# Reordering the opening of a macaron block: norm vectors first on a queue, weight pieces on two queues, squares in their own place, and chunks of 4, 4, 3, 3, 4, 4

### What does this kernel compute?

```python
x = x + 0.5 * swiglu_ffn(rmsnorm(x, ffn1_norm), ffn1_w_gate, ffn1_w_up, ffn1_w_down)
# rmsnorm(x, g) = x * rsqrt(mean(x*x) + EPS) * g
# swiglu_ffn(h, wg, wu, wd) = (silu(h @ wg) * (h @ wu)) @ wd
# D_MODEL = 1024 (8 tiles of 128), D_FF = 2816 (22 tiles of 128)
```

### What does the change do?

The norm vectors are loaded first on ScalarE's queue instead of on GpSimd's. The last two of tile 0's four weight pieces go from SyncE's queue to ScalarE's. The squares of the opening get eight places of their own (`squares1`), are formed up to two steps later in ScalarE's order, and are added in four wider steps rather than seven. The product that makes the mean is issued in the middle of tile 1's gate instead of before tile 1, so that the PSUM banks of tiles 1 to 3 are assigned anew. The chunks become 4, 4, 3, 3, 4 and 4 tiles, and three parts of the down projection (before: of chunks of 2) are begun early for chunks of 3.

```diff
-CHUNKS = (4, 2, 4, 4, 4, 4)
+CHUNKS = (4, 4, 3, 3, 4, 4)
...
+N_FIRST_SUMS = 4
...
         if _i < PLAIN:
-            BANK_USES += [("gate", _i)] * 2 + [("up", _i)] * 2
+            BANK_USES += [("gate", _i)] * 2
+            if _i == 1:
+
+                BANK_USES += BANK_USES[-8:-4]
+            B_UP.append(len(BANK_USES))
+            BANK_USES += [("up", _i)] * 2
             if _i == 0:
                 BANK_USES += [("mean", 0)] * 2
+            elif _i == 1:
+
+                BANK_USES += BANK_USES[-8:-6]
...
+    if len(BANK_USES) % 2:
+
+        BANK_USES.append(BANK_USES[-8])
...
+        with ExitStack() as opening:
+            alloc("h_first", [P, 2 * KT * TOKENS], F32, opening)
+            squares1 = alloc("squares1", [P, KT, TOKENS], F32, opening)
...
             for i in range(4):
-                sp.dma_start(flat(staged(0, 3 + i, 1)), w_slabs[0][:, i * GRANULE:(i + 1) * GRANULE]).then_inc(
-                    first_landed[i] if i < 3 else load_landed[0], 16)
+                if i < 2:
+                    sp.dma_start(flat(staged(0, 3 + i, 1)), w_slabs[0][:, i * GRANULE:(i + 1) * GRANULE]).then_inc(
+                        first_landed[i], 16)
                 d = 2 * i + 1
                 sp.dma_start(x_t[:, d], x_in[d]).then_inc(x_loaded[d], 16)
...
-            pool.dma_start(vec[:, 0:V_TAPS], vecs[:, 0:V_TAPS]).then_inc(vec_loaded, 16)
...
-            statistics(0, lambda h: pair(B_TILE[0] + 4)[:, h]).then_inc(mean_ready, 1)
-
             def plain_tile(i):
                 for w, done in enumerate((gate_ready, up_ready)):
-                    b = B_TILE[i] + 2 * w
+                    b = B_UP[i] if w else B_TILE[i]
                     wait_bank(b)
                     for k in range(KT):
+                        if i == 1 and w == 0 and k == 4:
+                            statistics(0, lambda h: pair(B_TILE[0] + 4)[:, h]).then_inc(mean_ready, 1)
...
             def early(n):
-                return 3 if n == 2 else 2
+                return 3 if n == 3 else 2
...
+            act.dma_start(vec[:, 0:V_TAPS], vecs[:, 0:V_TAPS]).then_inc(vec_loaded, 16)
             act.dma_start(x_t[:, 0], x_in[0]).then_inc(x_loaded[0], 16)
...
             for d in range(2, KT, 2):
+                if d >= 4:
+                    i = d // 2
+                    act.dma_start(flat(staged(0, 3 + i, 1)), w_slabs[0][:, i * GRANULE:(i + 1) * GRANULE]).then_inc(
+                        first_landed[i] if i < 3 else load_landed[0], 16)
                 act.dma_start(x_t[:, d], x_in[d]).then_inc(x_loaded[d], 16)
...
             def square(n, i):
-                if i >= 2:
-                    act.wait_ge(square_added if n else first_added, i - 1)
-                a.activation(squares2[:, i % 2], x_t[:, i], ACT.Square).then_inc(squared, 1)
+                if n and i >= 2:
+                    act.wait_ge(square_added, i - 1)
+                a.activation(squares2[:, i % 2] if n else squares1[:, i], x_t[:, i], ACT.Square).then_inc(squared, 1)
...
                              scale=vec[:, V_NORM1 + d:V_NORM1 + d + 1]).then_inc(prep_rounded, 1)
                 split_to(min(d + 2, 4))
+                if d >= 2:
+                    square(0, d - 2)
+            split_to(6)
+            for d in (KT - 2, KT - 1):
                 square(0, d)
             split_to(RING)
...
                 split_to(min(d + 2, 4))
-                if d == 1:
-                    dve.wait_ge(squared, 2)
-                    v.tensor_tensor(acc[:, :], squares2[:, 0], squares2[:, 1], ALU.add).then_inc(first_added, 2)
-                elif d:
-                    dve.wait_ge(squared, d + 1)
-                    dve.wait_ge(first_added, d)
-                    v.tensor_tensor(acc[:, :], acc[:, :], squares2[:, d % 2], ALU.add).then_inc(first_added, 1)
+                if d == 5:
+                    dve.wait_ge(squared, 4)
+                    v.tensor_tensor(squares1[:, 0:2], squares1[:, 0:2], squares1[:, 2:4], ALU.add).then_inc(first_added, 1)
+            split_to(6)
+            dve.wait_ge(squared, KT)
+            v.tensor_tensor(squares1[:, 4:6], squares1[:, 4:6], squares1[:, 6:8], ALU.add).then_inc(first_added, 1)
+            dve.wait_ge(first_added, 2)
+            v.tensor_tensor(squares1[:, 0:2], squares1[:, 0:2], squares1[:, 4:6], ALU.add).then_inc(first_added, 1)
+            dve.wait_ge(first_added, 3)
+            v.tensor_tensor(acc[:, :], squares1[:, 0], squares1[:, 1], ALU.add).then_inc(first_added, 1)
             split_to(RING)
```

More of the change, by code:

```diff
@@ L170 @@
 N_SLOPES = SLOTS * GROUPS
-BANK_USES, B_TILE, B_DOWN = [], [], []
+BANK_USES, B_TILE, B_UP, B_DOWN = [], [], [], []
 for _c, _n in enumerate(CHUNKS):
@@ L602, in statistics @@
                 pe.wait_ge(const_loaded, 16)
-                pe.wait_ge(square_added if n else first_added, KT)
+                if n:
+                    pe.wait_ge(square_added, KT)
+                else:
+                    pe.wait_ge(first_added, N_FIRST_SUMS)
                 for h in range(2):
@@ L680, in down_part @@
                     wait_bank(b)
+                    if BANK_USES[b - 8] != BANK_USES[b - 7]:
+                        wait_bank(b + 1)
                     pe.wait_ge(granule_split, g + 1)
@@ L1467, in _ @@
                 dve.wait_ge(gate_ready, i + 1)
-                if i == 0:
-                    dve.wait_ge(first_added, KT)
                 v.tensor_tensor(parts(gbuf), pair(B_TILE[i]), parts(rstd[:, :]), ALU.mult).then_inc(gate_scaled, 1)
@@ L1485, in _ @@
                 dve.wait_ge(gate_weighted, i + 1)
-                v.tensor_tensor(parts(hid), pair(B_TILE[i] + 2), parts(gbuf), ALU.mult).then_inc(hid_made, 1)
+                v.tensor_tensor(parts(hid), pair(B_UP[i]), parts(gbuf), ALU.mult).then_inc(hid_made, 1)
                 if i == 0:
```

### What did one profiled run look like?

One profiled execution on the slowest core, in us unless ns is written; L12 is line 12 of the kernel. 1 busy time (PEld: TensorE's weight loads), 2 busy tenths in 40 slices (PEclk: granted clock), 3 DMA queues, 4 the chain that ended last, 5 costly groups with the idle time before them and its releaser, 6 DMA issues.

```text
span 862.6 us, 12361 instructions; the slowest of 8 cores (859.0 to 862.6 us)
## 1 busy us (share of the span) xinstructions
PE 836.3 (97%) x4924; PEld 786.3 (91%) x4924; DVE 668.8 (78%) x968; ACT 398.4 (46%) x492; POOL 39.2 (5%) x36
## 2 busy tenths in 40 slices
PE   3999999999999999999999999999999999899997
PEld 3999999999999999999999989988997788888886
DVE  3989967877567757774776966967999986989886
ACT  4634333334133314431443244364233678698775
POOL 0000000000000000000000531100000003100000
PEclk9999999999999999999999999999999999999998
DMA  8220222214111411131123225456242576999993
GB/s 239 103 99 1 98 98 99 88 59 147 50 50 49 147 49 50 62 136 49 49 98 147 84 81 187 171 205 232 98 147 98 149 241 218 282 345 345 348 322 139
DMA packets 21257, 122.06 MB, mean 142 GB/s; under 512 B 2496, under 2 KB 2768, under 8 KB 9424
## 3 DMA queue, kind: packets, MB, share of 16 engines
q1 hardware_dynamic: 20448, 119.29, 40.1%
q10 hardware_dynamic: 576, 1.44, 0.5%
q0 software_dynamic: 176, 0.55, 0.2%
HBM read 120.74 MB, written 0.52 MB: 141 GB/s over the span
## 4 chain that ended last, share of the span: by engine, by line
PE 88%; DVE 5%; ACT 2%; DMA 2%; issue 1%; POOL 1%; SPq 1%; ACTq 0%; DVEq 0%
PE ps L563 11%; PE ps L564 11%; PE ps L565 11%; PE ps L652 9%; PE ps L651 9%; PE ps L648 9%; PE ps L593 8%; PE ps L595 8%; PE ps L597 8%; DVE w_lo L1409 3%; DMA raw<-w_slabs 2%; POOL y L543 1%; ACT w_hi L1104 1%; PE ps L617 1%; PE ps L839 1%
## 5 line engine op out<-in xcount | busy, mean ns | idle before, releaser
L1090 ACT ACTIVATE w_hi<-raw 128x1024 fp32r<-128x1024 f32 (+1 forms) x111 | 101.0, 916 | 164.0 <-PE ps L648 73.5
L1400 DVE TENSOR_TENSOR w_lo<-raw,w_hi 128x1024 fp32r<-128x1024 f32 (+1 forms) x111 | 115.6, 1048 | 43.7 <-ACT w_hi L1090 42.7
L1104 ACT ACTIVATE w_hi<-raw 128x1024 fp32r<-128x1024 f32 x98 | 102.6, 1057 | 87.0 <-PE ps L563 82.3
L1409 DVE TENSOR_TENSOR w_lo<-raw,w_hi 128x1024 fp32r<-128x1024 f32 x98 | 120.6, 1250 | 26.8 <-ACT w_hi L1104 26.5
L593 PE MATMUL ps<-f_hi,w_hi 128*128 128x352 f32 x352 | 113.1, 323 | 1.2 <-DVE f_lo L1538 1.2
L595 PE MATMUL ps<-f_lo,w_hi 128*128 128x352 f32 x352 | 113.3, 323 | 0.0
L651 PE MATMUL ps<-h_lo,w_hi 128*128 128x352 f32 x288 | 92.9, 322 | 0.0
L652 PE MATMUL ps<-h_hi,w_lo 128*128 128x352 f32 x288 | 92.9, 322 | 0.0
L648 PE MATMUL ps<-h_hi,w_hi 128*128 128x352 f32 x288 | 92.9, 322 | 0.0
L597 PE MATMUL ps<-f_hi,w_lo 128*128 128x352 f32 x352 | 84.8, 323 | 0.0
L563 PE MATMUL ps<-h_hi,w_hi 128*128 128x288 f32 (+2 forms) x224 | 72.5, 324 | 0.0
(11 more groups left out here) (217 smaller groups left out, 1749.1 us busy)
## 6 DMA issues: line engine op xcount, KB each, us to landing
raw<-w_slabs SPq DMA_DIRECT2D x64, 1024.0 KB, 5.1
raw<-w_slabs SPq DMA_DIRECT2D x18, 768.0 KB, 5.1
late_raw<-w_slabs SPq DMA_DIRECT2D x13, 1024.0 KB, 12.7
last_raw<-w_slabs SPq DMA_DIRECT2D x11, 1024.0 KB, 18.2
raw<-w_slabs SPq DMA_DIRECT2D x22, 256.0 KB, 3.5
later_raw<-w_slabs SPq DMA_DIRECT2D x4, 1024.0 KB, 19.4
x_t<-x_in ACTq DMA_DIRECT2D x4, 352.0 KB, 10.8
x_t<-x_in SPq DMA_DIRECT2D x4, 352.0 KB, 13.3
```

What stands on the lines that cost most here:

```text
L1104: a.activation(ring_slab(w_hi, s), raw_slab(s), ACT.Copy).then_inc(slab_rounded, 1)
L1400: v.tensor_tensor(ringed(w_lo, first, n, wide), staged(d, at, n, wide), ringed(w_hi, first, n, wide).bitcast(F32), ALU.subtract).then_inc( ...
L1409: v.tensor_tensor(ring_slab(w_lo, s), raw_slab(s), ring_slab(w_hi, s).bitcast(F32), ALU.subtract).then_inc(slab_split, 1)
```

### What were the times without the change?

| of the profiled execution | value |
| --- | --- |
| its own time | 864.4 us |
| span of its slowest core (core 2) | 862.6 us |
| TensorE (PE) busy | 836.3 us, 97% |
| VectorE (DVE) busy | 668.8 us, 78% |
| ScalarE (ACT) busy | 398.4 us, 46% |
| granted TensorE clock, the 8 cores | 0.997 to 0.999 |
| spans of the 8 cores | 859.0 to 862.6 us |

### What did the forecast say?

TensorE was taken to bound the kernel. From 864.5 us, 3.4 us for the opening and 1.2 us for the chunk of two's wait were subtracted, giving 859.9 us, 8 in 10 between 857.4 and 862.4.

### Did it help?

New time over old: 1.0039, so close to no change.

The changed kernel takes 867.75 us (median of 5 runs, 866.67 to 868.45) against 864.48 us before: a ratio of 1.0039, with a 95% interval of 1.0024 to 1.0053. It is slower by 3.3 us. The execution profiled took 867.75 us, with a span of 865.9 us on core 2; the execution before has 862.6 us there, so the two spans differ by the same 3.3 us.

A forecast was written before the change was run, and what follows sets the result against it.

The forecast's parts named there:

- the mean's product costs TensorE the same wherever it stands: Mean's product, moved into the middle of tile 1's gate: no change in TensorE's cost, so nothing for it in the sum.
- its way to the other side: Mean about 3.8 us later, delaying reciprocal and scaled tiles; TensorE waits at first down projection, near 866 us; slower 0.04.
- VectorE's idle 2.46 us: One idle stretch of VectorE, in which it could catch up after the later mean; otherwise TensorE waits.
- A second wait behind it, for loads held back: Behind the first down projection's wait, TensorE waits again with the loads held back; at 3 us each, near 866 us.
- the opening, 3.4 us gained: Up to tile 0's fourth step: steps 1, 2 and 3 back to back, step 3 near 18.7 us instead of 22.11.
- The first step: Step 0 of tile 0: norm vectors land before the first x and weight piece, so it starts near 9.3 us.
- the second: Step 1 of tile 0: starts near 14.8 us; ScalarE starts on its weight piece at 13.26 us, unchanged.
- the fourth piece: Tile 0's fourth weight piece: ScalarE gets it at 15 to 16 us instead of 19.88, with load balanced over two queues.
- the chunks: Chunks of three put six early down products, not three, before the last tile, so the 1.2 us wait should go.

### Why was the prediction wrong?

The main cause of the slower time is the later place of the mean's product. Issued in the middle of tile 1's gate, with nothing else changed, it made the kernel take 870.27 us instead of 864.54: TensorE waits 3.2 us for the last hidden rest (`f_lo`, what rounding leaves of the hidden values) of the first chunk and then, on most cores, runs at half clock. With the rest of the change kept and the product two steps earlier, that wait measured 1.3 us and the time 864.92 us instead of 867.75.

- **Failed: "the mean's product costs TensorE the same wherever it stands."** True of its own 1.2 us of TensorE, but the mean also starts VectorE's reciprocal and all that follows from it. It was issued four steps of 0.96 us later against TensorE's work. The prediction put this delay at nothing in its sum, named it only as its way to the other side, with 0.04 for a slower kernel, and took VectorE's idle 2.46 us as room to catch up. There was none: from the reciprocal to the `f_lo` the work lasted 49.37 us before and 49.35 us in the changed kernel and in both kernels that differ only in where the mean's product stands, and the idle time is VectorE waiting for ScalarE, which waits for VectorE. The reciprocal came 3.53 us later, the `f_lo` 3.51 us. With the product two steps (1.92 us) earlier the wait was 1.9 us shorter. The chain had some 0.6 us in hand (3.5 us of delay, and TensorE 0.3 us earlier, gave a wait of 3.2). A second wait behind it, for loads held back, which the prediction feared as well, did not come: behind the 3.2 us wait TensorE's list has none of the kind.
- **Left out: the clock after a wait.** After the 3.2 us wait the granted clock is 0.50, 1.2 GHz, on seven of the eight cores, and three products last 4.5 us instead of 2.9 on the slowest. After the 1.3 us wait of the kernel with the earlier mean it stays at 1.00 on all eight. The page "TensorE: Matmul & The Clock Gate" of the Trainium skill describes, under "What's actually happening", a clock of half or full rate that goes by recent activity; the two levels in this trace, 0.50 and 1.00, agree.
- **Mis-sized: the opening, 3.4 us gained.** Measured are 0.3 us at the end of tile 0, on the profiled core. The first step began at 10.48 us, not 9.3, since x came later than the norm vectors; the second at 14.09, right behind the first, instead of the 14.8 predicted, its piece being taken up at 11.03 us, not 13.26. The decisive term is the fourth piece: predicted at 15 to 16 us on ScalarE's queue, taken up at 18.15 (before: 19.88, behind three pieces of 256 KB and three x tiles of 128x704 float32 in SyncE's queue, 1.87 MB and not over 2 as the prediction has it). The "DMA: Bandwidth & Descriptors" page of the Trainium skill says under "Issuing engines are not separate DMA queues" that transfers started by different engines interleave on the same 16 DMA engines; the gain here of 1.7 us instead of 4 to 5 fits that, though the run doesn't show which engine held the piece up. And the one gap of 2.24 us that was left put the next steps at half clock: the fourth step lasted 3.26 us where it took about 2 before, which gave back 1.2 us. With the loads alone changed, no core fell to half clock there and the kernel took 863.47 us, 1.1 less than before; why the gaps run together in the changed kernel stays open, the later squares being the likely cause.
- **Right: the chunks.** The 1.2 us wait of the chunk of two is gone. With the chunks alone changed the kernel took 862.57 us, 2.0 us less than before; 1.24 us of that is the gap that closed.

Of the 7.9 us between the 859.9 us predicted and the measured 867.75, the wait with its half clock makes 3.2 + 1.7 and the opening 3.4 - 0.3 = 3.1, about 8.0 together on the profiled core.

### What carries over to other kernels?

Before an operation is moved later in an engine that shows no wait, follow what its result starts, to the next place where that engine meets the result again, and find how much is in hand there. Idle time of the engine in between is room only if its releaser isn't itself fed by that engine; measure the stretch from first to last instruction in two traces, and if it is the same to a few hundredths of a microsecond, every delay passes through. Price a wait of TensorE by its length and by the clock behind it (here 3.2 us, and on most cores 1.5 to 2.8 us more), and watch that several short waits aren't merged into a long one: two of about 1.2 us kept the clock here, one of 2.24 us did not. Where the slowest core sets the time, look at all cores before a single one's timeline is called typical.

### What did the runs show of the hardware?

TensorE's clock after a wait did not go by the wait's length alone. From the third step of tile 0 on and at the waits for `f_lo`, over all cores of the six profiled executions, it stayed at 1.00 after every gap of up to 1.75 us. It fell to 0.50 after gaps of 1.79 and 1.87 us (the kernel with the earlier mean, cores 2 and 7) and of 2.00, 2.19 and 2.24 us (the changed kernel, cores 6, 5 and 2). After the 3.2 us wait it fell to 0.50 on 14 of 16 cores of the two kernels that have it, but core 5 of the changed kernel and core 6 of the kernel with the mean moved alone kept 1.00:

```profile
core 5: us, PE busy (x), PEclk, DMA share, GB/s
...
86.00:96.00 10.00, 7.59 (x47) 1.00 0.11 22
```

The cost behind that same wait was 1.5 to 1.7 us on eleven of the cores, 2.6 to 2.8 us on three and 0.1 us on the two that kept the clock.

With the four weight pieces taken through one queue, the latest core took up the last piece at 19.5 to 20.2 us; through two queues, with the norm vectors moved as well, at 18.5 us.
